# One VectorE step moved ahead of two others in the chunk loop of two recurrent mixers

**Trace summary.** One profiled execution on the slowest core, in us unless ns is written; L12 is line 12 of the kernel. 1 busy time (PEld: TensorE's weight loads), 2 busy tenths in 40 slices (PEclk: granted clock), 3 DMA queues, 4 the chain that ended last, 5 costly groups with the idle time before them and its releaser, 6 DMA issues. The chain is left out here.

```text
span 5827.5 us, 55271 instructions
## 1 busy us (share of the span) xinstructions
PE 5572.2 (96%) x22275; PEld 3817.3 (66%) x22275; DVE 1214.7 (21%) x2260; ACT 1037.4 (18%) x1822; POOL 77.1 (1%) x94
## 2 busy tenths in 40 slices
PE   8989999998999999999995899999999999999995
PEld 4445544554444488445764688888888888888884
DVE  3334413343000001204662101100101010111112
ACT  3512111232000000512441111101010101111111
POOL 0000000000000000000001000000000000000001
PEclk9989999999999999999996999999999999999997
DMA  4161023211111111432220445454545454454545
GB/s 184 41 229 39 20 87 114 90 37 39 43 37 36 30 44 71 131 120 83 85 68 17 157 135 169 143 172 140 162 153 154 141 167 148 132 171 136 170 143 189
DMA packets 667697, 645.17 MB, mean 111 GB/s; under 512 B 17459, under 2 KB 602162, under 8 KB 665522
## 3 DMA queue, kind: packets, MB, share of 16 engines
q1 hardware_dynamic: 654896, 599.30, 33.0%
q0 software_dynamic: 8288, 27.29, 1.3%
q10 hardware_dynamic: 4386, 16.82, 0.7%
HBM read 544.77 MB, written 98.60 MB: 110 GB/s over the span
## 5 line engine op out<-in xcount | busy, mean ns | idle before, releaser
L3106 PE MATMUL psum<-arena 128*128 128x272 f32 x7168 | 1646.2, 393 | 6.5 <-DVE arena L3018 3.3
L3106 PEld LDWEIGHTS psum<-arena 128*128 128x128 f32 x7168 | 1362.3, 190 | 288.9 <-issue 8.3
L3121 PE MATMUL psum<-arena 128*128 128x272 f32 x3584 | 831.9, 392 | 0.0
L3121 PEld LDWEIGHTS psum<-arena 128*128 128x128 f32 x3584 | 676.6, 190 | 136.0
L1282 PE MATMUL psum<-arena 128*128 128x512 f32 x1408 | 606.8, 594 | 5.1 <-DMA arena<-in_ffn_w_up 5.1
L1282 PEld LDWEIGHTS psum<-arena 128*128 128x128 f32 x1408 | 268.3, 191 | 343.2 <-issue 343.2
L3039 DVE TENSOR_TENSOR arena<-arena,psum 128x512 f32 x224 | 154.1, 688 | 1503.6 <-ACT arena L3059 1503.6
L1301 PE MATMUL psum<-arena 128*128 128x256 f32 x1408 | 305.0, 379 | 0.0
L1566 PE MATMUL psum<-arena 128*128 128x512 f32 (+1 forms) x680 | 300.0, 600 | 1.7 <-DMA arena<-in_ab_w_in 1.7
L3059 ACT ACT_TABLE_LOAD x112 | 143.7, 1283 | 860.6 <-PE psum L3106 860.6
L1301 PEld LDWEIGHTS psum<-arena 128*128 128x128 f32 x1408 | 267.1, 190 | 36.5 <-issue 0.5
(11 more groups left out here) (415 smaller groups left out, 4489.6 us busy)
## 6 DMA issues: line engine op xcount, KB each, us to landing
arena<-in_moe_w_gate SPq DMA_DIRECT2D x112, 1024.0 KB
arena<-in_moe_w_up SPq DMA_DIRECT2D x112, 1024.0 KB
arena<-in_moe_w_down SPq DMA_DIRECT2D x64, 1792.0 KB, 8.2
y_dram<-zeros SPq DMA_DIRECT2D x1, 22528.0 KB, 68.6
arena<-in_c_w_in SPq DMA_DIRECT2D x8, 2048.0 KB, 9.4
y_dram<-arena ACTq DMA_DIRECT2D x8, 2048.0 KB, 6.6
arena<-in_ab_w_in SPq DMA_DIRECT2D x7, 2048.0 KB, 7.9
z_dram<-arena SPq DMA_DIRECT2D x52, 256.0 KB, 2.2
```

The costliest lines, as they stand in the source:

```text
L3106: last = nc.tensor.matmul(g.ps[:, 2 * f + a, 0:N], wup[b][:, k, a * 256 + f * P:a * 256 + (f + 1) * P], xt[:, k, 0:N], start=(k == 0), sto ...
L3121: last = nc.tensor.matmul(g.ps[:, 4 + b, 0:N], wdn[b][:, k, :], hid[:, k, 0:N], start=(k == 0), stop=(k == EF_T - 1))
```

**Starting point.**

- median of 3 runs: 5831.49 us (5829.22 to 5831.59)
- the profiled execution: 5829.22 us, span 5827.5 us
- mean granted TensorE clock: 0.973 of full speed
- PE busy: 5572.2 us (96%)
- DVE busy: 1214.7 us (21%)
- ACT busy: 1037.4 us (18%)
- `normed` runs in the first mixer: 8 times, 1104.3 to 1398.3 us
- `normed` runs in the second mixer: 8 times, from about 2738 to 3100 us

**Task.**

```python
def gated_chunkwise(q, k, v, log_f):
    mask = _causal_mask()[:, :, None]
    g_cum = jnp.cumsum(_to_chunks(log_f), axis=-2)
    def step(state, inp):
        qc, kc, vc, gc = inp
        diff = gc[:, :, :, None, :] - gc[:, :, None, :, :]
        decay = jnp.exp(jnp.where(mask, diff, -jnp.inf))
        scores = jnp.einsum('bhid,bhjd,bhijd->bhij', qc, kc, decay)
        g_last = gc[:, :, -1:, :]
        o = (jnp.einsum('bhij,bhjv->bhiv', scores, vc)
             + jnp.einsum('bhid,bhdv->bhiv', qc * jnp.exp(gc), state))
        state = (jnp.exp(g_last[:, :, 0, :])[..., None] * state
                 + jnp.einsum('bhjd,bhjv->bhdv', kc * jnp.exp(g_last - gc), vc))
        return state, o
    ...

def hgrn2_mixer(h, lb, w_in, norm_g, w_out):
    ...
    o = gated_chunkwise(qh, k, heads(i), log_f)
    o = rms_norm(o, norm_g) * jax.nn.silu(heads(g))
    return o.reshape(b, t, d).astype(h.dtype) @ w_out
```

**Change tried.** In the VectorE loop of both mixers `normed(c - 1)` goes ahead of `pick(c, 0)` and `pick(c, 1)`. Nothing else changes: the same instructions, with the same waits, on the same engines.

```diff
@@ -1944,12 +1944,11 @@
                     residual(c - 2, 1)
                 if now:
                     differences(c, 2)
+                if before:
+                    normed(c - 1)
                 if now:
                     pick(c, 0)
                     pick(c, 1)
-                if before:
-                    normed(c - 1)
-                if now:
                     queries(c, 2)
                     differences(c, 3)
                     pick(c, 2)
```

**Predicted.** The prediction took TensorE to bound the round in both loops. Stalls of 7 x 3.3 + 7 x 2.7 = 42 us, less some 2 us for round 1, gave about +40 us: 5871 us, range 5857 to 5884.

**After the run.** Run time went up by 1.1%.

The changed kernel takes 5895.1 us (median of 4, 5893.64 to 5900.15) against 5830.35 us for the kernel before in the same comparison: a ratio of 1.0114, 95% interval 1.0102 to 1.0127. That is 65 us more, where about 40 us were forecast.

A forecast was written before the change was run, and what follows sets the result against it.

The forecast's parts named there:

- `normed` would start no earlier: VectorE loops of both mixers: `normed` still waits for ScalarE's square root, so moving it ahead of the picks gains no time.
- TensorE would stand still for the pick: At `scores(c, 2)`, rounds 1 to 7: waits of about 3.3 us in the first mixer, 2.7 us in the second.
- nothing would give the loss back later in the round: TensorE has no later wait to absorb the loss; the opposite, a tighter rest of round at 5831 us, no change, got 0.04.
- The step that failed: Both mixers' stalls added: 7 x 3.3 + 7 x 2.7 = 42 us, some 2 us off for round 1, about +40 us.

**Why the prediction had the direction right and the size wrong.**

**The main cause.** `normed` is the VectorE step that scales the previous chunk's output once ScalarE's square root is there; a pick is VectorE's copy of a score product out of PSUM, and TensorE's next score product waits for it because it writes the same banks. Moving `normed` ahead of the two picks made TensorE wait for the first pick, 37.3 us in 14 rounds, and after 10 of these 14 waits its clock was granted at half speed for some microseconds, so that its busy time grew by 30.4 us. Together that is the 68 us by which the profiled span grew. With the waits filled by matmuls whose results nobody uses, so that the clock stayed up, the same order of VectorE took 5871.38 us instead of 5895.1 (1.0070 instead of 1.0114 times the kernel before). The 24 us between the two medians are the clock's share by the timed runs. That they are less than the 30.4 us of the trace is not resolved here: the runs of the kernel before alone spread over 5824.77 to 5834.38 us beside the filled one.

**That `normed` would start no earlier was right.** It waits for ScalarE's square root. VectorE idled for 2.61 us before its first instruction, a reciprocal, in the kernel before, when the picks were already done, and for 7.35 us in the changed one. The longer idle time is the sum of what stood there before: 3.35 us idle ahead of the picks, 1.38 us of picks and the 2.61 us.

**That TensorE would stand still for the pick was right, and its length too.** The prediction read about 3.3 us a round in the first mixer and 2.7 in the second from where `normed` ended and TensorE arrived, with less in round 1, 40 us in all. Measured are 3.25 and 2.51 us and 37.3 us in all. That it is this pick, and not an earlier `normed` as such, was shown by putting `normed` between the two picks: the second mixer then took 361.4 us from its first `normed` to its last, as before, and the whole kernel only 23 us more.

**That nothing would give the loss back later in the round was right.** TensorE's idle time over the whole span grew from 255.3 to 292.8 us, by 37.5 us, and the stalls alone are 37.3.

**The step that failed is the sum.** It took each stall at its length, 7 x 3.3 + 7 x 2.7 us, and put nothing for the matmuls behind it, since the change adds no work. The change adds no instruction, but the same eight matmuls of a gate product, 3.60 us before, took 5.63 us behind the stall, and the score product ahead of them 1.12 us instead of 0.66. The granted clock, as a share of full speed, was 1.00 ahead of the stall, 0.50 in the score product behind it, 0.62 in the stretch with the gate product, and then 1.00 again. The missing term, matmuls at half the clock behind the stalls, is 30.4 us in the profiled execution, nearly as much as the stalls themselves. It put the time above the range, whose upper end was 5884 us. The trace of the kernel before already held a case of it: behind a wait of 7.78 us at the end of the first mixer's loop, TensorE's eight transposes took 1.97 us at a granted clock of 0.50, where the earlier rounds have them at 1.04 us.

**The cause of the slow matmuls was tested from both sides.** With VectorE in its old order and only a wait added to TensorE, the kernel took 5877.0 us, 46 us more than before on the same chip, though TensorE waited for only 28.6 us: gate products behind the wait took up to 6.16 us there too, against 3.65 us without one. With VectorE in its new order and the wait filled, they took 3.60 us. So it is TensorE's idle time that brings the lower clock, and not what VectorE does beside it. The Trainium skill, "TensorE: Matmul & The Clock Gate", section "What's actually happening", says that "the default state is throttled, and activity releases the throttle"; this trace agrees, with 0.50 behind the wait and 1.00 some 7 us later, when matmuls had followed one another without a gap.

What stays open is why some waits leave the clock alone: of six waits of 3.25 us in the first mixer of the changed kernel, four were followed by slow matmuls and two were not. In the same mixer it was two of six waits of 2.62 us with only the wait added, and five of six of 2.65 us with `normed` between the picks.

**What to carry to other kernels.**

A wait put on an engine that had none can cost more than its length if that engine is TensorE and it had been running at the full clock, as it did here after 10 of 14 waits: look at the duration of the same matmuls ahead of and behind existing gaps in the trace, or at the granted clock there, and add a term for it. Before moving a step ahead of another on a side engine, ask what the main engine comes to first: work for that step belongs in the gap in which the side engine waits anyway, and what has to wait for a third engine belongs behind it. When a sum by stalls falls short, compare the busy time of the main engine before and after: if the same instructions are busy for longer, the rest is not in the waits.

**What the runs showed of the hardware that was not expected.**

Waits as short as 1.87 us were followed by TensorE's lower clock (a gate product of 6.16 us instead of 3.65 behind such a wait, in the kernel with the added wait). The length of a wait alone did not decide: with the added wait, slow matmuls came after six of six waits of 1.87 to 2.15 us in the second mixer and after two of six of 2.62 us in the first; with `normed` between the picks they came after five of six of 2.65 us; and in the changed kernel the gate product behind 3.25 us of waiting took 5.77 us in one round and 3.60 us in another. And a matmul of the program with 512 columns of f32 ran as two instructions of about 0.44 us, so that work sized by the program's count came out twice as long.
